# A gated ConvFFN on one core: the value half read from its banks, and the down projection moved between a and v

## The chip, the cores and the metric

The kernel runs on one core of a Trainium2 chip. The metric is the device time in microseconds (us), taken as the median of three runs. TensorE multiplies matrices (PE in the profile; PEld is its weight load), VectorE (DVE) and ScalarE (ACT) work element by element, GpSimd (POOL) here prepares weights, and SyncE (SP) issues the loads of weights. Each engine runs its own list of instructions in order, and the engines wait for each other through semaphores.

## The reference

One inference step of a two-layer backbone, over 128 context tokens and 1024 latent tokens (a grid of 16 rows by 64) with 1024 features. Each layer has a recurrent mixer and then this feed-forward part, which the change touches:

```python
def conv_ffn(xn, w_in, conv_w, conv_b, w_out, rows):
    a, v = _split(xn @ w_in, (D_FF, D_FF))          # D_FF = 2816
    if rows is None:
        a = dwconv_seq(a, conv_w[1])                # context: width 3
    else:
        a = dwconv_grid(a, conv_w, rows)            # latent grid: 3x3
    h = jax.nn.gelu(a + conv_b) * v
    return h @ w_out
```

All is in fp32. The kernel gets the precision from three matmuls for one: it splits each operand into an upper and a lower part (`xh`, `xl`; `wh`, `wl`; `hh`, `hl`) and adds upper by upper, upper by lower and lower by upper.

## The kernel before

Features lie on the partitions, tokens on the free axis: 1152 tokens, worked on in three groups `c` of 384. A *block* is one 128x1024 piece of weights. A projection block makes one 128-feature tile for all tokens: for each group c it runs 8 x 3 matmuls into bank `pj[c]`, 72 in all. D_FF is 22 such tiles, taken in `FP` = 11 *pairs* p, with t = 0, 1 in a pair: blocks a0, v0, a1, v1. The down projection of a pair is two blocks more: 24 groups of 6 matmuls, each into one of four banks `mb[0..3]`, which VectorE adds to `y` (line 2146).

Who does what for one tile t: ScalarE copies a from the banks into a padded grid (`pads`, lines 1577 to 1592), VectorE computes the convolution as 12 *taps* (`conv_tap`, line 2099: 9 over the latent grid, 3 small ones over the context), ScalarE applies the gelu (line 1604), VectorE multiplies by v (`value`, line 2118), ScalarE rounds the product to `hh` (`upper`, line 1608), VectorE forms the rest `hl` (`low`, line 2123). The value v itself is copied from the banks to `vv` in SBUF by ScalarE (`values`, line 1594), so that the banks are free as soon as they are copied.

TensorE may start a group c of any projection block when `pj_free[c]` says that the last content of that bank was taken, and a group of the down projection when `mb_free[i]` says that its bank was added. The last group of a block signals `w_used` in place of `pj_full` or `mb_full`.

The first pair stands ahead of the loop; turns 1 to 10 of the loop are alike: TensorE does a0, v0, a1, v1 of pair p and then the down projection of pair p-1. The down projection of pair 10 follows the loop (`down_last`). VectorE's turn: the products and lower parts left over from the pair before (`finish`), 12 taps of t=0, the product, 8 taps of t=1, then the 24 adds with the last four taps of t=1 between them. In the first pair it clears y (line 2190) in place of the adds.

Weights: SP loads block n into `raw[n % 2]` (line 599), GpSimd splits it (`wh`, then `wl`, lines 692 and 694; I call the two together a *split*) once TensorE has used block n-2. SP's queue also carries, in layer 0 only, loads of `ada_w` for the conditioning vectors; each is used by 8 small matmuls after a block (`ada(j)`), and has one buffer. The string given to `stream` (line 644) sets the order of loads: w a weight block, a a conditioning block. The order of the weight blocks in memory is set by `ffn_blocks` (line 2320). `PER` lists by how much each semaphore is raised in a turn of a loop.

Of the kernel before, what the change touches and what calls it, by code (L numbers as in the profile page):

```python
# [32 lines left out]
              'h_new': 2,  # L33
# [10 lines left out]
              'h_new': 2,  # L44
# [82 lines left out]
              'h_new': 2,  # L127
# [10 lines left out]
              'mb_full3': 4,  # L138
              'pj_full0': 4,
# [7 lines left out]
              'h_new': 2,  # L147
# [9 lines left out]
              'mb_full3': 4,  # L157
              'pj_full0': 4,
# [203 lines left out]
def build(nc, a):  # L362
# [10 lines left out]
    with ctx:  # L373
# [52 lines left out]
        vv = [sb(f"vv{t}", [128, T], scope=ffn_scope) for t in range(2)]  # L426
        sb("under_norm", [128, TG + KT * TG - 2 * T], scope=ffn_scope)
# [104 lines left out]
        def sems(names):  # L532
# [23 lines left out]
        conv_loaded, a_padded, conv_done, gelu_done, hh_ready, hl_ready, pads_clear, h_new = sems(  # L556
            "conv_loaded a_padded conv_done gelu_done hh_ready hl_ready pads_clear h_new")
# [33 lines left out]
        def _(sp):  # L591
# [52 lines left out]
            stream("ffn_b", FP - 1, "wawawawaww")  # L644
# [61 lines left out]
        def _(pe):  # L706
# [420 lines left out]
            def ffn(layer):  # L1127
# [7 lines left out]
                with n.loop(pe, f"pe.ffn{layer}", FP - 1):  # L1135
                    for j in range(4):
                        project_all(slot())
                        if with_ada:
                            ada(j)
                    down()  # L1140
# [70 lines left out]
        def _(act):  # L1211
# [365 lines left out]
            def pads(t, s, parts=range(3)):  # L1577

                for c in parts:
# [10 lines left out]
                if parts[-1] == 2:  # L1590
                    fn(tick[:, :], eps[:, :], COPY).then_inc(a_padded, 1)  # L1591
                    act.wait_ge(a_padded, n.next(a_padded))
# [6 lines left out]
            def down_read():  # L1599

                for s in range(2):
                    act.wait_ge(w_used[s], n.before(w_used[s]))
# [9 lines left out]
            def finish():  # L1612

                down_read()
                upper(0)
                upper(1)

            def pair(with_down):
                if with_down:
                    finish()  # L1620
                pads(0, slot())
                values(0, slot())
                s = slot()
                pads(1, s, range(1))
                gelu(0)
                pads(1, s, range(1, 3))
                values(1, slot())
                if with_down:
                    for _ in range(2):
                        n.next(w_used[slot()])  # L1630
# [778 lines left out]
```

## Time and profile before

| | |
|---|---|
| median of 3 runs | 3729.48 us (3724.38 to 3731.45) |
| the profiled execution | 3731.45 us, its span 3729.4 us |
| PE busy | 3386.2 us, 91% of the span |
| DVE busy | 1945.9 us, 52% |
| ACT busy | 796.5 us, 21% |
| POOL busy | 999.7 us, 27% |
| mean granted clock of TensorE | 0.937 of 2.4 GHz |
| taps over the grid (line 2116, 128x1024) | 591.6 us, 352 of them |
| adds to y (line 2146) | 260.0 us, 480 of them |
| copies of v (vv, line 1244) | 65.1 us, 132 of them |

The span is the time between the first and the last instruction of the profiled execution; the device time lies 2 us above it. The two ConvFFN phases run from about 1066 to 1960 us (layer 0) and from about 2838 to 3670 us (layer 1). A matmul of 384 columns is listed with 340 to 350 ns, but they overlap; one starts every 0.17 us at full clock, so that a projection block takes 12.5 us. In the down projection VectorE's adds come 1.055 us apart where nothing else stands between them, the time of a group. A load of `ada_w` lands 3.6 us after its issue, one of `raw` 3.3.

### The profile page before, as it was taken

The page shows a single profiled execution, that of the slowest core. Times are in us where ns is not written, and L with a number is a line of the kernel's source. Part 1 is how long each engine was busy: PE and PEld are TensorE (multiplying, and loading weights), DVE is VectorE, ACT ScalarE, POOL GpSimd, SP SyncE. Part 2 cuts the span into 40 slices and gives each one's busy share as a digit, 9 for nine tenths or more (in the row PEclk, how much of TensorE's full clock was granted, in tenths as well). Part 3 has the DMA queues.
Part 4 walks back from the last instruction along what each step waited for, and adds up shares of the span by engine and source line. Part 5 has one row for each costly group of instructions (what it writes and reads, how often), then busy time and mean ns, then how long its engine had stood idle before and what let it go on. Part 6 is the DMA issues. An engine that isn't in the chain of part 4 may idle for free. (4 is left out here: it accounts for less than half of the span.)

```text
span 3729.4 us, 49355 instructions
## 1 busy us (share of the span) xinstructions
PE 3386.2 (91%) x19579; PEld 3300.9 (89%) x19579; DVE 1945.9 (52%) x2395; ACT 796.5 (21%) x1513; POOL 999.7 (27%) x435
## 2 busy tenths in 40 slices
PE   8899999987989999999997988888698999999995
PEld 8788888986989999999997877777698999999995
DVE  1333332222277766666666233434327777777775
ACT  1433332112041111111112332332213111111110
POOL 1211111112213433433330211111122334344340
PEclk8899999988999999999998988989899999999998
DMA  4111111112311112111122101101231111111112
GB/s 165 42 47 55 55 58 58 54 66 94 111 64 66 59 67 73 68 62 56 56 96 80 33 26 39 41 25 41 79 114 41 39 41 39 45 39 45 39 39 102
DMA packets 86089, 225.58 MB, mean 60 GB/s; under 512 B 8000, under 2 KB 45120, under 8 KB 85872
## 3 DMA queue, kind: packets, MB, share of 16 engines
q1 hardware_dynamic: 44064, 163.16, 12.8%
q10 hardware_dynamic: 41936, 61.17, 4.8%
q8 instruction: 64, 1.05, 0.1%
q14 instruction: 25, 0.20, 0.0%
HBM read 193.89 MB, written 30.41 MB: 60 GB/s over the span
## 5 line engine op out<-in xcount | busy, mean ns | idle before, releaser
L711 PE MATMUL bank<-xh,wh 128*128 128x384 f32 x3888 | 1359.9, 350 | 89.2 <-DVE xl L2095 36.3
L711 PE MATMUL bank<-xl,wh 128*128 128x384 f32 x3888 | 1334.6, 343 | 0.0
L711 PE MATMUL bank<-xh,wl 128*128 128x384 f32 x3888 | 1332.0, 343 | 0.0
L692 POOL TENSOR_TENSOR wh<-raw,ones 128x1024 fp32r<-128x1024 f32 x206 | 437.3, 2123 | 2628.7 <-PE bank L711 1603.8
L711 PEld LDWEIGHTS bank<-xh,wh 128*128 128x128 f32 x3888 | 758.5, 195 | 118.6 <-issue 78.7
L711 PEld LDWEIGHTS bank<-xl,wh 128*128 128x128 f32 x3888 | 758.9, 195 | 0.5
L711 PEld LDWEIGHTS bank<-xh,wl 128*128 128x128 f32 x3888 | 756.8, 195 | 0.0
L2116 DVE SCALAR_TENSOR_TENSOR cc<-pad,cw,cc 128x1024 f32<-128x1024 f32 x352 | 591.6, 1681 | 11.8
L694 POOL TENSOR_TENSOR wl<-raw,wh 128x1024 fp32r<-128x1024 f32 x206 | 557.3, 2705 | 16.2
L711 PE MATMUL bank<-hh,wh 128*128 128x384 f32 x1056 | 362.7, 343 | 29.9 <-DVE hl L2126 16.2
L2146 DVE TENSOR_TENSOR y<-y,bank 128x384 f32<-128x384 f32 x480 | 260.0, 553 | 194.0 <-PE bank L711 187.8
L711 PE MATMUL bank<-hl,wh 128*128 128x384 f32 x1056 | 360.8, 342 | 0.0
L711 PE MATMUL bank<-hh,wl 128*128 128x384 f32 x1056 | 360.5, 341 | 0.0
L711 PEld LDWEIGHTS bank<-hh,wh 128*128 128x128 f32 x1056 | 201.5, 191 | 31.5 <-DVE hl L2126 16.8
L711 PEld LDWEIGHTS bank<-hl,wh 128*128 128x128 f32 x1056 | 201.6, 191 | 0.0
L711 PEld LDWEIGHTS bank<-hh,wl 128*128 128x128 f32 x1056 | 201.6, 191 | 0.0
L1244 ACT ACTIVATE vv<-bank 128x384 f32<-128x384 f32 x132 | 65.1, 493 | 522.1 <-PE bank L711 522.1
L711 PEld LDWEIGHTS bank<-cond,ada_w 128*128 128x128 f32 x1280 | 159.3, 199 | 13.7 <-DMA ada_w<-in_ada 13.7
L711 PE MATMUL bank<-cond,ada_w 128*128 128x2 f32 x1280 | 154.3, 251 | 13.3 <-DMA ada_w<-in_ada 13.3
L1784 DVE TENSOR_TENSOR diag<-bank,ident 128x384 f32<-128x384 f32 x24 | 13.4, 558 | 259.7 <-PE bank L711 259.5
L2114 DVE TENSOR_SCALAR cc<-pad,cw 128x1024 f32<-128x1024 f32 x44 | 56.2, 1278 | 176.8 <-ACT tick L1591 176.6
L711 PE MATMUL bank<-y 128*128 128x128 f32 x1152 | 144.8, 291 | 0.0
(232 smaller groups left out, 2786.6 us busy)
## 6 DMA issues: line engine op xcount, KB each, us to landing
raw<-in_w SPq DMA_DIRECT2D x206, 512.0 KB, 3.3
ada_w<-in_ada SPq DMA_DIRECT2D x80, 512.0 KB, 3.6
residual_scratch<-y ACTq DMA_DIRECT2D x9, 1536.0 KB, 5.6
xg<-residual_scratch ACTq DMA_DIRECT2D x9, 1536.0 KB, 7.9
xr<-mixer_scratch ACTq DMA_DIRECT2D x16, 576.0 KB, 3.8
front<-in_ada SPq DMA_DIRECT2D x16, 512.0 KB, 7.7
y<-in_x SPq DMA_DIRECT2D x1, 4608.0 KB, 19.6
mixer_scratch<-hout ACTq DMA_DIRECT2D x24, 192.0 KB, 1.9
```

Of the source, the lines that this page charges most:

```text
L692: nc.gpsimd.tensor_tensor(wh[s][:, :], raw[s][:, :], ones[:, 0:1].broadcast_to([128, 1024]), ALU.mult).then_inc(w_hi[s], 1)
L694: nc.gpsimd.tensor_tensor(wl[s][:, :], raw[s][:, :], wh[s][:, :].bitcast(f32), ALU.subtract).then_inc(w_ready[s], 1)
L711: return nc.tensor.matmul(out, lhsT, rhs, start=start, stop=stop)
L1244: fn(out, pj[c][0:out.shape[0], 0:TG], COPY, scale=scale).then_inc(pj_free[c], 1)
L1784: link(v.tensor_tensor(diag[:, :, :], g3(mb[GRAM_BANK[norm]][:, 0:TG]), chunk_row(ident[:, :], 3), ALU.mult))
L2114: link(v.tensor_scalar(dst, src, w, None, ALU.mult), done)
L2116: link(v.scalar_tensor_tensor(dst, src, w, dst, ALU.mult, ALU.add), done)
L2146: give(v.tensor_tensor(dst, dst, mb[i][:, 0:TG], ALU.add), mb_free[i])
```

## The change

The value half is no longer copied. VectorE multiplies by it where it lies: three products of 128x384 with `pj[c]` as second operand, each freeing its bank. The buffers `vv` and the semaphore `h_new` go. TensorE's order of blocks in a turn becomes a0, down(p-1), v0, a1, v1, and the same for the weights in memory and for SP's loads. VectorE's order becomes: the 24 adds with the 12 taps of t=0 between them, product and lower part of t=0, the 12 taps of t=1, product and lower part of t=1. ScalarE's becomes: pads 0, gelu 0, upper 0, pads 1, gelu 1, upper 1. In the first pair the clearing of y stands between the taps and the product of t=0.

```diff
@@ -423,8 +425,7 @@
-        vv = [sb(f"vv{t}", [128, T], scope=ffn_scope) for t in range(2)]
-        sb("under_norm", [128, TG + KT * TG - 2 * T], scope=ffn_scope)
+        sb("under_norm", [128, TG + KT * TG], scope=ffn_scope)
@@ -641,7 +642,7 @@
-            stream("ffn_b", FP - 1, "wawawawaww")
+            stream("ffn_b", FP - 1, "wawwwawawa")
@@ -1133,11 +1134,14 @@
                 with n.loop(pe, f"pe.ffn{layer}", FP - 1):
-                    for j in range(4):
+                    project_all(slot())
+                    if with_ada:
+                        ada(0)
+                    down()
+                    for j in range(1, 4):
                         project_all(slot())
                         if with_ada:
                             ada(j)
-                    down()
                 return down_last()
@@ -1587,48 +1591,37 @@
-            def values(t, s):
-
-                for c in range(3):
-                    evacuate(s, c, vv[t][:, tg(c)])
...
             def upper(t):
-                act.wait_ge(h_new, n.next(h_new))
+                act.wait_ge(pj_free[2], n.before(pj_free[2]))
                 fn(hh[:, t, :], cc[t][:, :], COPY).then_inc(hh_ready, 1)
...
             def pair(with_down):
-                if with_down:
-                    finish()
                 pads(0, slot())
-                values(0, slot())
-                s = slot()
-                pads(1, s, range(1))
-                gelu(0)
-                pads(1, s, range(1, 3))
-                values(1, slot())
                 if with_down:
                     for _ in range(2):
                         n.next(w_used[slot()])
+                gelu(0)
+                dve_takes(slot())
+                upper(0)
+                pads(1, slot())
                 gelu(1)
+                dve_takes(slot())
+                upper(1)
@@ -2115,13 +2107,13 @@
-            def value(t):
+            def value(t, s):
 
                 dve.wait_ge(gelu_done, n.next(gelu_done))
-                link(v.tensor_tensor(cc[t][:, :], cc[t][:, :], vv[t][:, :], ALU.mult), h_new)
-
-            def low(t):
-
+                for c in range(3):
+                    full_ = w_used[s] if c == 2 else pj_full[c]
+                    dve.wait_ge(full_, n.next(full_))
+                    give(v.tensor_tensor(cc[t][:, tg(c)], cc[t][:, tg(c)], pj[c][:, 0:TG], ALU.mult), pj_free[c])
                 dve.wait_ge(hh_ready, n.next(hh_ready))
                 link(v.tensor_tensor(hl[:, t, :], cc[t][:, :], hh[:, t, :].bitcast(f32), ALU.subtract), hl_ready)
@@ -2144,8 +2136,8 @@
-                            if j % 4 == 3 and j < 16:
-                                conv_tap(1, 8 + j // 4)
+                            if j % 2:
+                                conv_tap(0, j // 2)
@@ -2165,29 +2157,21 @@
             def pair(turn, with_down, column, saved=0):
-                if with_down:
-                    finish()
                 set_taps(turn)
-                for _ in range(4):
-                    act_takes(slot())
-                for tap in range(12):
-                    conv_tap(0, tap)
-                value(0)
-                for tap in range(8):
-                    conv_tap(1, tap)
+                act_takes(slot())
                 if with_down:
                     down()
                 else:
-                    for tap in range(8, 12):
-                        conv_tap(1, tap)
+                    for tap in range(12):
+                        conv_tap(0, tap)
                     dve.wait_ge(x_saved, saved)
                     link(v.memset(y[:, :, :], 0.0))
+                value(0, slot())
+                act_takes(slot())
+                for tap in range(12):
+                    conv_tap(1, tap)
+                value(1, slot())
                 if column is not None:
                     conditioning(column)
@@ -2330,9 +2313,10 @@
     for p in range(FP):
-        blocks += [a_(2 * p), v_(2 * p), a_(2 * p + 1), v_(2 * p + 1)]
+        blocks.append(a_(2 * p))
         if p:
             blocks += down(p - 1)
+        blocks += [v_(2 * p), a_(2 * p + 1), v_(2 * p + 1)]
```

How the instructions stand now is shown at three places of the loop of layer 1. First TensorE where block a0 ends, before the change: the next matmuls are those of v0, and they wait for a bank that ScalarE's pad copy frees.

```order
L711 MATMUL bank<-xh,wl 128x384
L727 REGISTER_ALU [waits w_ready1]
L711 MATMUL bank<-xh,wh 128x384 [waits pj_free0]
L711 MATMUL bank<-xl,wh 128x384
L711 MATMUL bank<-xh,wl 128x384
```

After the change the down projection follows a0, and it waits for `hl` of the pair before:

```order
L712 MATMUL bank<-xh,wl 128x384
L1083 ISA
L1091 ISA [waits w_ready1,hl_ready]
L712 MATMUL bank<-hh,wh 128x384 [waits mb_free0]
L712 MATMUL bank<-hl,wh 128x384
```

What moved: the two down blocks, from behind v1 to behind a0.

Second VectorE at the first adds of the down projection, before the change. The adds are the rows y<-y,bank, a tap is a row cc<-pad:

```order
L2146 TENSOR_TENSOR y<-y,bank 128x384 [waits mb_full0]
L1772 REGISTER_ALU
L2146 TENSOR_TENSOR y<-y,bank 128x384 [waits mb_full1]
L1772 REGISTER_ALU
L2146 TENSOR_TENSOR y<-y,bank 128x384 [waits mb_full2]
L1772 ISA
L2146 TENSOR_TENSOR y<-y,bank 128x384 [waits mb_full3]
L2116 SCALAR_TENSOR_TENSOR cc<-pad,cw,cc 128x1024
L1749 REGISTER_ALU
L1772 REGISTER_ALU [waits dve_order]
L2146 TENSOR_TENSOR y<-y,bank 128x384 [waits mb_full0]
```

After the change:

```order
L2138 TENSOR_TENSOR y<-y,bank 128x384 [waits mb_full0]
L1764 REGISTER_ALU
L2138 TENSOR_TENSOR y<-y,bank 128x384 [waits mb_full1]
L2104 ISA
L2106 TENSOR_SCALAR cc<-pad,cw 128x1024 [waits a_padded]
L1741 REGISTER_ALU
L1764 REGISTER_ALU [waits dve_order]
L2138 TENSOR_TENSOR y<-y,bank 128x384 [waits mb_full2]
L1764 ISA
L2138 TENSOR_TENSOR y<-y,bank 128x384 [waits mb_full3]
L2108 SCALAR_TENSOR_TENSOR cc<-pad,cw,cc 128x1024
```

What moved: a tap, now of t=0, stands behind each second add, where it stood behind each fourth.

Third VectorE around the product. Before the change (here of t=0) it is one instruction on `vv`, with the last taps of t=0 ahead of it and the taps of t=1 behind:

```order
L2116 SCALAR_TENSOR_TENSOR cc<-padc,cw,cc 128x128 [waits dve_order]
L1749 REGISTER_ALU
L2116 SCALAR_TENSOR_TENSOR cc<-padc,cw,cc 128x128 [waits dve_order]
L2121 TENSOR_TENSOR cc<-cc,vv 128x1152 [waits gelu_done,conv_done]
L2112 REGISTER_ALU [waits h_new]
L2114 TENSOR_SCALAR cc<-pad,cw 128x1024 [waits a_padded]
L1749 REGISTER_ALU
L2116 SCALAR_TENSOR_TENSOR cc<-pad,cw,cc 128x1024 [waits dve_order]
```

After the change, at the end of the turn (t=1), there are three, which read the banks:

```order
L2108 SCALAR_TENSOR_TENSOR cc<-padc,cw,cc 128x128 [waits dve_order]
L1741 REGISTER_ALU
L2108 SCALAR_TENSOR_TENSOR cc<-padc,cw,cc 128x128 [waits dve_order]
L2115 REGISTER_ALU [waits gelu_done,conv_done]
L2116 TENSOR_TENSOR cc<-cc,bank 128x384 [waits pj_full0]
L2116 TENSOR_TENSOR cc<-cc,bank 128x384 [waits pj_full1]
L2115 REGISTER_ALU
L2116 TENSOR_TENSOR cc<-cc,bank 128x384 [waits w_used1]
L2118 TENSOR_TENSOR hl<-cc,hh 128x1152 [waits hh_ready]
```

What moved: the bank's release. TensorE's next a0 waits for `pj_free0`, which the first of the three products now signals, behind all taps of t=1 and the gelu.

## Rows read from the trace of the kernel before

**Rows 1.** Stretches; us, busy time (instructions) of PE, PEld, DVE, ACT, POOL, PEclk.

```profile
1200.00:1600.00 400.00, 400.00 (x2413) 400.00 (x2412) 265.88 (x261) 51.23 (x96) 151.30 (x58) 1.00 0.19 66
```

**Rows 2.** TensorE's waits: us in total, times, longest.

```profile
PE bank L711 <- DVE hl L2126: 16.2, 2, 8.1
...
PE bank L711 <- ACT pad L1587: 11.3, 3, 7.8
```

**Rows 3.** Order of time, ScalarE, layer 1: start, duration, instruction, idle before.

```profile
3202.13 0.49 ACT L1587 ACTIVATE pad<-bank 128x384 f32<-128x384 f32 x1 [3.67 <-PE bank L711]
...
3214.61 0.49 ACT L1244 ACTIVATE vv<-bank 128x384 f32<-128x384 f32 x1 [3.67 <-PE bank L711]
```

**Rows 4.** Order of time, VectorE, the same stretch.

```profile
3221.09 0.74 DVE L2116 SCALAR_TENSOR_TENSOR cc<-padc,cw,cc 128x128 f32<-128x128 f32 x2
...
3223.22 1.36 DVE L2121 TENSOR_TENSOR cc<-cc,vv 128x1152 f32<-128x1152 f32 x1 [1.40 <-ACT cc L1606]
```

**Rows 5.** Order of time, GpSimd, the same stretch.

```profile
3202.17 1.89 POOL L692 TENSOR_TENSOR wh<-raw,ones 128x1024 fp32r<-128x1024 f32 x1 [7.05 <-PE bank L711]
3204.15 2.72 POOL L694 TENSOR_TENSOR wl<-raw,wh 128x1024 fp32r<-128x1024 f32 x1
...
3214.72 2.90 POOL L692 TENSOR_TENSOR wh<-raw,ones 128x1024 fp32r<-128x1024 f32 x1 [7.85 <-PE bank L711]
```

**Rows 6.** Order of time, ScalarE, a turn of layer 0.

```profile
1206.98 0.49 ACT L1587 ACTIVATE pad<-bank 128x384 f32<-128x384 f32 x1 [3.67 <-PE bank L711]
...
1221.24 0.49 ACT L1244 ACTIVATE vv<-bank 128x384 f32<-128x384 f32 x1 [3.67 <-PE bank L711]
```

**Rows 7.** Order of time, VectorE, the same turn of layer 0.

```profile
1207.59 0.75 DVE L2114 TENSOR_SCALAR cc<-pad,cw 128x1024 f32<-128x1024 f32 x1 [4.72 <-ACT tick L1591]
...
1222.80 0.74 DVE L2116 SCALAR_TENSOR_TENSOR cc<-padc,cw,cc 128x128 f32<-128x128 f32 x2
```

**Rows 8.** Stretches of 1 us around two ends of waits of TensorE.

```profile
884.00:885.00 1.00, 0.02 (x1) 0.00 (x0) 0.10 (x1) 0.77 (x1) 0.00 (x0) 1.00 0.94 369
...
886.00:887.00 1.00, 0.68 (x3) 0.69 (x4) 0.26 (x1) 0.33 (x1) 0.00 (x0) 0.74 0.00 0
...
889.00:890.00 1.00, 1.00 (x4) 0.62 (x3) 0.33 (x1) 0.00 (x0) 0.00 (x0) 0.55 0.30 120
...
2898.00:2899.00 1.00, 0.80 (x2) 0.80 (x3) 0.97 (x1) 1.00 (x4) 0.00 (x0) 0.50 0.00 0
...
2903.00:2904.00 1.00, 1.00 (x6) 1.00 (x5) 0.96 (x2) 0.00 (x0) 0.00 (x0) 0.62 0.00 0
```

**Rows 9.** VectorE's adds (line 2146) and taps in the down projection, by line and in time.

```profile
L2146 DVE TENSOR_TENSOR y<-y,bank x480: 545/554/556, 1170.2 to 3641.2; 128x384 f32<-128x384 f32 x160
...
1256.27 1.28 DVE L2116 SCALAR_TENSOR_TENSOR cc<-pad,cw,cc 128x1024 f32<-128x1024 f32 x1
1257.67 1.02 DVE L2146 TENSOR_TENSOR y<-y,bank 128x384 f32<-128x384 f32 x2
...
3244.27 1.88 DVE L2116 SCALAR_TENSOR_TENSOR cc<-pad,cw,cc 128x1024 f32<-128x1024 f32 x1
...
3252.72 1.62 DVE L2116 SCALAR_TENSOR_TENSOR cc<-padc,cw,cc 128x128 f32<-128x128 f32 x1
```

**Rows 10.** First pairs of layers 0 and 1, VectorE and ScalarE, order of time.

```profile
1083.50 0.74 DVE L2116 SCALAR_TENSOR_TENSOR cc<-padc,cw,cc 128x128 f32<-128x128 f32 x2
...
1081.77 0.49 ACT L1244 ACTIVATE vv<-bank 128x384 f32<-128x384 f32 x1 [3.67 <-PE bank L711]
...
2839.50 1.56 DVE L2114 TENSOR_SCALAR cc<-pad,cw 128x1024 f32<-128x1024 f32 x1 [1.33 <-ACT tick L1591]
...
2851.97 0.74 DVE L2116 SCALAR_TENSOR_TENSOR cc<-padc,cw,cc 128x128 f32<-128x128 f32 x2
...
2887.19 7.74 DVE L2190 MEMSET y<- 128x9216 f32 x1 [1.99 <-issue]
...
2853.03 0.49 ACT L1244 ACTIVATE vv<-bank 128x384 f32<-128x384 f32 x1 [3.67 <-PE bank L711]
```

More of the change, by code:

```diff
@@ L32 @@
               'conv_done': 2,
-              'h_new': 2,
               'pj_free0': 4,
@@ L43 @@
               'conv_done': 2,
-              'h_new': 2,
               'pj_free0': 4,
@@ L126 @@
               'gelu_done': 2,
-              'h_new': 2,
               'hh_ready': 2,
@@ L138 @@
               'mb_full3': 4,
+              'pj_free0': 2,
+              'pj_free1': 2,
+              'pj_free2': 2,
               'pj_full0': 4,
@@ L146 @@
               'gelu_done': 2,
-              'h_new': 2,
               'hh_ready': 2,
@@ L157 @@
               'mb_full3': 4,
+              'pj_free0': 2,
+              'pj_free1': 2,
+              'pj_free2': 2,
               'pj_full0': 4,
@@ L554, in build @@
         y_new, out_stored = sems("y_new out_stored")
-        conv_loaded, a_padded, conv_done, gelu_done, hh_ready, hl_ready, pads_clear, h_new = sems(
-            "conv_loaded a_padded conv_done gelu_done hh_ready hl_ready pads_clear h_new")
+        conv_loaded, a_padded, conv_done, gelu_done, hh_ready, hl_ready, pads_clear = sems(
+            "conv_loaded a_padded conv_done gelu_done hh_ready hl_ready pads_clear")
         mix_loaded, gates_logs, gates_rows, gates_exp, m_stored, cols_ready = sems(
@@ L1575, in project_out, with pads @@
                 return last_block
-            def pads(t, s, parts=range(3)):
-                for c in parts:
+            def pads(t, s):
+                for c in range(3):
                     job(s, c)
@@ L1589, in pads, with dve_takes @@
                     n.next(pj_free[c])
-                if parts[-1] == 2:
-                    fn(tick[:, :], eps[:, :], COPY).then_inc(a_padded, 1)
-                    act.wait_ge(a_padded, n.next(a_padded))
-            def values(t, s):
-                for c in range(3):
-                    evacuate(s, c, vv[t][:, tg(c)])
-            def down_read():
-                for s in range(2):
-                    act.wait_ge(w_used[s], n.before(w_used[s]))
+                fn(tick[:, :], eps[:, :], COPY).then_inc(a_padded, 1)
+                act.wait_ge(a_padded, n.next(a_padded))
+            def dve_takes(s):
+                for c in range(2):
+                    n.next(pj_full[c])
+                    n.next(pj_free[c])
+                n.next(w_used[s])
+                n.next(pj_free[2])
             def gelu(t):
@@ L2116, in conv_tap @@
                     link(v.scalar_tensor_tensor(dst, src, w, dst, ALU.mult, ALU.add), done)
-            def value(t):
+            def value(t, s):
                 dve.wait_ge(gelu_done, n.next(gelu_done))
-                link(v.tensor_tensor(cc[t][:, :], cc[t][:, :], vv[t][:, :], ALU.mult), h_new)
-            def low(t):
+                for c in range(3):
+                    full_ = w_used[s] if c == 2 else pj_full[c]
+                    dve.wait_ge(full_, n.next(full_))
+                    give(v.tensor_tensor(cc[t][:, tg(c)], cc[t][:, tg(c)], pj[c][:, 0:TG], ALU.mult), pj_free[c])
                 dve.wait_ge(hh_ready, n.next(hh_ready))
@@ L2166, in set_taps @@
                 link(v.tensor_copy(cw[:, :, :], conv[:, bass.ds(p * 2, 2), :]))
-            def finish():
-                value(1)
-                low(0)
-                low(1)
             def pair(turn, with_down, column, saved=0):
-                if with_down:
-                    finish()
                 set_taps(turn)
-                for _ in range(4):
-                    act_takes(slot())
-                for tap in range(12):
-                    conv_tap(0, tap)
-                value(0)
-                for tap in range(8):
-                    conv_tap(1, tap)
+                act_takes(slot())
                 if with_down:
@@ L2202, in ffn @@
                     pair(turn + 1, True, None if column is None else turn * 4 + 56)
-                finish()
                 return down_last()
```

4 lines of the change are left out of this document (removed).

## The prediction

> **What bounds the kernel now.** I read the stretches first, then the waits by engine, then one pair of blocks of the ConvFFN on each engine in order of time. In 400 us in the middle of layer 0's ConvFFN TensorE is busy for 400.00 us at full clock [rows 1]. VectorE is busy for 266 us there and ScalarE for 51. So in the two ConvFFN phases TensorE's own work is the time, and ScalarE's copies, which the change takes away, cost nothing. TensorE's only waits there are two of 8.1 us for `hl`, before the last down projection of each layer, and one of 7.8 us for `pad`, in layer 1's first pair [rows 2]. The question is therefore whether the new order lets another engine hold TensorE up, 20 turns of the loop over.
>
> **What is removed.** Six ScalarE copies of `vv` per pair, and a handshake. TensorE does not wait for them in a turn. Worth 0.
>
> **What is added, in the pair's end.** The banks of v are now freed by VectorE's product `cc*bank`, which stands behind the twelve taps and the gelu. In layer 1 the same chain, from the end of an a-block to the product, stands in the old trace for t=0. ScalarE starts the last pad copy at 3202.13 [rows 3]; VectorE's taps end at 3221.09 + 0.74 = 3221.83 and its product starts at 3223.22 [rows 4]. GpSimd's two splits, at 3202.17 and 3214.72, lie inside it [rows 5], as they will after the change: each is released by the end of a block, and again an a-block and a v-block end there. The v-block ends at 3214.61 (ScalarE's third copy starts then [rows 3]). For t=1 of the new order this is the end of the pair, and only the v-block stands beside the chain. The next a-block needs bank 0, free after the first third of the product: 3223.22 + 0.55 (an add of the same shape, one operand in a bank [rows 9]) + 0.10 for the signal - 3214.61 = 9.3 us of idle per pair. For t=0 the chain has the two down blocks and the v-block beside it, 38 us, and costs nothing.
>
> Layer 0 has conditioning matmuls after each block. From the last pad copy to the last v copy there are 1221.24 - 1206.98 = 14.26 us [rows 6] against 3214.61 - 3202.13 = 12.48 in layer 1, so 1.78 us for one group. The taps run from 1207.59 to 1222.80 + 0.74 = 1223.54 [rows 7], 15.95 us, as only one split meets them; the next waits for weights that queue behind the conditioning load on SP, before and after. From the end of the taps to the product are 3223.22 - 3221.83 = 1.39 us. TensorE restarts at 1223.54 + 1.39 + 0.65 = 1225.58; v and the group after it end at 1221.24 + 1.78 = 1223.02. Idle 2.5 us per pair.
>
> **The clock after these waits.** Layer 1's old wait of 7.8 us ends at 2898.20. The granted clock is still 0.50 there (1.2 GHz) and comes back to 2.4 GHz within the slice of 2903, which has 0.62 [rows 8]. That is 5.4 us at half speed after the restart, 2.7 us lost. A wait of 2.3 us (884.02 to 886.32) was followed by half speed up to 889.9: 0.74, 0.50, 0.50, 0.55 [rows 8], or 3.4 us and 1.7 us lost. So I take 9.3 + 2.7 = 12.0 us in layer 1 and 2.5 + 1.7 = 4.2 in layer 0; the bounds of the latter are 0 (other waits as short left the clock alone) and 2.7 for the clock. Ten turns each: 120 + 42 = 162 us.
>
> **What is moved: twelve taps in the down projection.** The old order put 4 taps into the 24 adds, three of them small; the new one puts all 12 of conv 0 there, one behind each second add. Spacings: add to add or to tap 0.48 us (two adds of 0.55 take 1.02), tap to add 1.40 (1256.27 to 1257.67) [rows 9]. So two adds and a tap take 2 x 0.48 + 1.40 = 2.36 us; TensorE makes two groups in 2.11 (one each 1.055 us). Pair by pair, beginning with the short first tap (0.75 us [rows 7]), VectorE is 2.55 us late at the 19th group. Four banks allow 3 x 1.055 - 0.55 = 2.6 us, so alone it would just fit. But GpSimd's split of the next weights falls in: it is released in the middle, when the first down block ends. Taps meeting a split took 1.88 us instead of 1.28, and a small one 1.62 for 0.35 [rows 9]; laid along the new order, wh costs 0.65 and wl 1.4, together 2.05 us. In layer 1 the split released by the a-block's end still runs when the first tap comes and costs another 1.4 by the time the slack of the first groups is used. Late by 2.55 + 2.05 = 4.6 less 2.6, TensorE stalls 2.0 us a turn in layer 0, and 3.4 in layer 1. Ten turns each: 54 us. Bounds: 0, if the taps keep up as the 4 did; 6 a turn (two splits, each costing the 3.0 us or so by which the taps in a row with two splits, 19.1 us, exceed those with hardly any, 13.2).
>
> The weights' own way is not longer: SP and GpSimd see the same blocks a block's time ahead, and the conditioning load that moved ahead of three weight loads has 12.5 us where a load takes 3.6.
>
> The Trainium skill, "SBUF — State Buffer", "Who interferes with whom", says a VectorE instruction with two SBUF inputs and a GpSimd one that reads SBUF exclude each other for the whole instruction, and that one with a single SBUF input is free of it. The adds and the new products have a bank as second input, and the adds never exceed 0.556 us here [rows 9]: the trace agrees. For the taps the rule speaks against the change, as it moves two-input instructions under a split; by it a split could cost its whole length, the second rival below.
>
> **First and last pairs.** In the first pair of a layer the clearing of y (7.74 us, 1.99 before it) now stands between conv 0 and the product. Layer 1: the taps end at 2851.97 + 0.74, then 9.73 and 0.1 + 0.65, so the bank is free at 2863.2; v ends at 2853.03 [rows 10]: 10.2 + 2.7 for the clock. The old 7.8 + 2.7 goes. Net +2.4. Layer 0: taps end 1084.24, bank free 1094.7; v and its group end at 1081.77 + 1.78 [rows 10]: 11.2 + 2.7 = +13.9, where nothing was lost before. The last pair: `hl` comes 1.6 (three products) + 1.3 (ScalarE's copy) + 1.5 (difference) = 4.4 us after the product starts; in layer 1 that is 13.0 us after v's end against 8.1, +4.9; in layer 0 6.3 and some 2 of a split, +0.2. Sum 21.4.
>
> **Sum.** 162 + 54 + 21.4 = 237 us. The profiled execution took 3731.45 us (span 3729.4, 2.05 around it), so 3969; it lies 2.0 above the median of 3729.48, from which I forecast 3967.
>
> **Rivals.**
> - VectorE keeps up within the down projection. For it: in the old order it idles 0.50 us at almost every add. Against: 2.36 is more than 2.11. Without the 54 us, 3915.
> - A split costs the taps its full length, 4.6 us (1.89 + 2.72 [rows 5]), instead of 2.05. For it: the small tap of 1.62 us, which waited out a whole wh. 2.55 x 20 = 51 more, 4020.
> - No split meets the taps of conv 1. In the first pair of layer 1 they take 13.2 us (2839.50 to 2852.71 [rows 10]), hardly disturbed. Then the wait falls to 0 in layer 0 and, with 19.1 - 13.2 = 5.9 us less, to 3.4 in layer 1, with 1.7 for the clock. 3969 - 42 - 69 = 3858. Against it: the splits are released by the ends of the same blocks.
> - The end of the pair hides the product. If taps, gelu and the first third of the product took less than the v-block (12.5 us against 21.7 now), only the old stall of layer 1's first pair would be left, and its end: faster, 3729.5 - 10.5 = 3719. It decides at 12.5 us; the least disturbed taps alone took 13.2. This needs VectorE to be much faster than any row.
>
> **How the numbers follow.** Chances: forecast 0.72, keeps up 0.12, full length 0.11, no split 0.03, hidden 0.01, and something between that ends within 0.2% (about 7 us, which a measurement of this kernel cannot tell from no change) 0.01. Within the forecast: +-20 for layer 0's clock, +-25 for the stall in the down phase, +-13 for the wait of layer 1. The range runs from just under the first rival to just over the second: 3900 to 4030. Faster 0.01, same 0.01, slower 0.98.
>
> **What will show it.** TensorE's waits must name VectorE's `cc<-cc,bank` line: ten of about 9 us, ten of 2.5 and two of 10 to 11. The clock must be 0.50 after them. A turn must grow by 12.0 + 3.4 = 15.4 us in layer 1 and by 4.2 + 2.0 = 6.2 in layer 0. In the down phase TensorE must wait 2 to 3.4 us a turn for the adds of y. ScalarE's copies of `vv` must be gone without effect. The prediction is wrong if TensorE is still busy throughout in the turns, or if the largest wait names another line, such as weights or the pad copies.

## The result: 6.5% slower, as the profile shows it

| | before | after |
|---|---|---|
| median of 4 runs | 3727.54 us (3724.38 to 3731.45) | 3972.55 us (3966.06 to 3973.50) |
| ratio, with its 95% interval | | 1.0653 (1.0637 to 1.0668) |
| mean granted clock | 0.937 | 0.918 |
| a turn of layer 0's loop (TensorE, mean of 8) | 82.41 us | 88.75 us |
| a turn of layer 1's loop | 75.27 us | 91.00 us |

The change costs 245 us. The twenty turns account for 10 x 6.34 + 10 x 15.73 = 221 us of it. All times are of the chip's usual state; one execution of e3 below, of 4470 us at a granted clock of 0.70, is left out.

On the page of the profile after, with line numbers of the new kernel, read the busy times and then the idle time at each row's end:

```profile
PE 3448.7 (87%) x19579; PEld 3332.8 (84%) x19579; DVE 1854.5 (47%) x2483; ACT 736.0 (19%) x1381; POOL 968.1 (24%) x435
...
L712 PE MATMUL bank<-xh,wh 128*128 128x384 f32 x3888 | 1378.2, 354 | 225.3 <-DVE cc L2116 141.7
...
L2108 DVE SCALAR_TENSOR_TENSOR cc<-pad,cw,cc 128x1024 f32<-128x1024 f32 x352 | 573.8, 1630 | 6.9
...
L2138 DVE TENSOR_TENSOR y<-y,bank 128x384 f32<-128x384 f32 x480 | 247.1, 551 | 278.1 <-PE bank L712 256.3
...
L2116 DVE TENSOR_TENSOR cc<-cc,bank 128x384 f32<-128x384 f32 x132 | 68.8, 551 | 217.9 <-PE bank L712 185.2
```

VectorE and ScalarE do less than before: 1854.5 us against 1945.9, and 736.0 against 796.5. TensorE is the engine that waits, and 141.7 us of its idle time ends with line 2116, the new product `cc*bank`. TensorE's waits, one by one (in total, times, longest):

```profile
PE bank L712 <- DVE cc L2116: 141.7, 22, 11.2
...
PE bank L712 <- DVE y L2138: 32.2, 30, 1.5
...
PE bank L712 <- DVE hl L2118: 22.7, 2, 12.8
...
PE bank L712 <- ACT pad L1591: 3.5, 2, 2.6
```

These lines answer to [rows 2]. The wait of 7.8 us for `pad` is gone (11.3 became 3.5) and the two for `hl` have grown from 16.2 to 22.7. The first line is new. Its 22 waits are ten of 9.22 to 9.33 us in layer 1 and ten of 2.70 to 2.78 in layer 0, one at the start of each turn of the loops, and one in each layer's first pair, 11.24 and 10.20.

The end of a turn of layer 1, in order of time (start, duration, instruction, idle before):

```profile
3133.34 0.49 ACT L1591 ACTIVATE pad<-bank 128x384 f32<-128x384 f32 x1 [3.67 <-PE bank L712]
...
3153.06 1.25 ACT L1607 ACTIVATE cc<-cc,cw 128x1152 f32<-128x1152 f32 x1 [19.13 <-DVE cc L2108]
...
3133.96 1.87 DVE L2106 TENSOR_SCALAR cc<-pad,cw 128x1024 f32<-128x1024 f32 x1 [9.88 <-ACT tick L1594]
...
3152.23 0.74 DVE L2108 SCALAR_TENSOR_TENSOR cc<-padc,cw,cc 128x128 f32<-128x128 f32 x2
3154.51 1.48 DVE L2116 TENSOR_TENSOR cc<-cc,bank 128x384 f32<-128x384 f32 x3 [1.54 <-ACT cc L1607]
...
3145.45 0.34 PE L712 MATMUL bank<-xh,wl 128*128 128x384 f32 x1
3155.11 0.69 PE L712 MATMUL bank<-xh,wh 128*128 128x384 f32 x1 [9.32 <-DVE cc L2116]
```

From the start of the last pad copy to the product are 3154.51 - 3133.34 = 21.17 us. The block v1, which alone stands beside that chain, is done at 3145.79. TensorE starts again 0.60 us after the product begins, when its first third has freed bank 0. Before, the same chain was 21.09 us long (3223.22 - 3202.13, [rows 3, 4]) and held nothing up, since `vv` had taken v out of the banks by then.

The clock around such waits (stretch; its length, then busy time of PE, PEld, DVE, ACT and POOL, the granted clock, DMA share, GB/s), first 400 us of layer 0, then an end of a turn in layer 0, with the row of its wait, and one in layer 1:

```profile
1200.00:1600.00 400.00, 383.40 (x2227) 379.82 (x2226) 222.76 (x265) 36.46 (x63) 129.10 (x55) 0.96 0.18 62
...
1301.00:1302.00 1.00, 0.00 (x0) 0.00 (x0) 0.50 (x2) 0.37 (x1) 0.00 (x0) 0.64 0.00 0
1303.59 0.69 PE L712 MATMUL bank<-xh,wh 128*128 128x384 f32 x1 [2.70 <-DVE cc L2116]
1308.00:1309.00 1.00, 1.00 (x7) 1.00 (x6) 0.83 (x1) 0.00 (x0) 0.92 (x2) 0.95 0.00 0
3147.00:3148.00 1.00, 0.00 (x0) 0.00 (x0) 0.96 (x2) 0.00 (x0) 1.00 (x1) 0.95 0.00 0
3155.00:3156.00 1.00, 0.89 (x3) 0.89 (x4) 0.99 (x3) 0.00 (x0) 0.00 (x0) 0.50 0.00 0
3158.00:3159.00 1.00, 1.00 (x7) 1.00 (x6) 0.58 (x1) 0.00 (x0) 0.00 (x0) 0.93 0.00 0
```

Where TensorE was busy 400.00 of 400 us at clock 1.00 [rows 1], it is busy 383.40 at 0.96. In this turn of layer 1 the clock falls to 0.50 (1.2 GHz) some 2.1 us into the wait and stays there for 3.0 us of work; over the ten turns that work at half speed lasts 3.0 to 6.0 us. In layer 0 it falls 0.4 us into the wait and stays there for some 4.5 us after the restart at 1303.59.

The rest of a turn is in the down projection. GpSimd, VectorE and TensorE in one of layer 1:

```profile
3081.02 2.40 POOL L695 TENSOR_TENSOR wl<-raw,wh 128x1024 fp32r<-128x1024 f32 x1
3091.90 1.90 POOL L693 TENSOR_TENSOR wh<-raw,ones 128x1024 fp32r<-128x1024 f32 x1 [8.48 <-PE bank L712]
3093.87 3.25 POOL L695 TENSOR_TENSOR wl<-raw,wh 128x1024 fp32r<-128x1024 f32 x1
...
3081.59 2.38 DVE L2106 TENSOR_SCALAR cc<-pad,cw 128x1024 f32<-128x1024 f32 x1
...
3092.04 2.84 DVE L2108 SCALAR_TENSOR_TENSOR cc<-pad,cw,cc 128x1024 f32<-128x1024 f32 x1
...
3095.93 2.26 DVE L2108 SCALAR_TENSOR_TENSOR cc<-pad,cw,cc 128x1024 f32<-128x1024 f32 x1
...
3099.26 1.28 DVE L2108 SCALAR_TENSOR_TENSOR cc<-pad,cw,cc 128x1024 f32<-128x1024 f32 x1
...
3095.61 0.45 PE L712 MATMUL bank<-hh,wh 128*128 128x384 f32 x1 [1.52 <-DVE y L2138]
...
3098.93 0.44 PE L712 MATMUL bank<-hh,wh 128*128 128x384 f32 x1 [0.94 <-DVE y L2138]
```

The split that the end of the first down block releases meets two taps, which take 2.84 and 2.26 us where the others take 1.28; TensorE runs out of free banks behind each. Read the starts and ends together. `wh` ends at 3093.80, and the tap that began under it ends at 3094.88, 1.08 later. `wl`, begun at 3093.87, takes 3.25 us, and 2.40 where no tap was beside it (3110.37); it ends at 3097.12, and the second tap 1.07 after that. The adds between, whose second input is a bank, keep their 0.55 us. So it looks as if a tap and a split's instruction take turns. This is the rule of the Trainium skill, "SBUF — State Buffer", "Who interferes with whom", that a VectorE instruction with two SBUF inputs and a reading GpSimd one shut each other out; by this trace the tap pays only for what is left of the split's instruction when it comes, (2.84 - 1.28) + (2.26 - 1.28) = 2.5 us, since the adds pass during the rest.

The first tap of the turn, which has one tile as input, is stretched as well: at 3081.59 it takes 2.38 us under `wl`, against 0.75 alone [rows 7], and ends 0.55 us after it. The prediction wrote that an instruction with a single SBUF input is free of a split; it left out the condition in the same section of the Trainium skill ("SBUF — State Buffer", "Who interferes with whom"), that the instruction be outside VectorE's 2-port modes. In which mode this tap ran, the trace does not show; what it shows free of the splits are the adds and products, with a bank as input.

In layer 0 the group of conditioning matmuls stands between a0 and the down projection. The same places there:

```profile
1320.52 2.41 POOL L695 TENSOR_TENSOR wl<-raw,wh 128x1024 fp32r<-128x1024 f32 x1
...
1322.80 0.75 DVE L2106 TENSOR_SCALAR cc<-pad,cw 128x1024 f32<-128x1024 f32 x1
...
1334.10 1.86 DVE L2108 SCALAR_TENSOR_TENSOR cc<-pad,cw,cc 128x1024 f32<-128x1024 f32 x1
...
1337.02 2.29 DVE L2108 SCALAR_TENSOR_TENSOR cc<-pad,cw,cc 128x1024 f32<-128x1024 f32 x1
```

The first tap comes when the first split is all but over and loses nothing, where it loses 2.38 - 0.75 = 1.63 us in layer 1. The second split, whose `wh` begins at 1332.94, is met 1.16 us later instead of 0.14 us, and costs (1.86 - 1.28) + (2.29 - 1.28) = 1.6 us instead of 2.5.

### The profile page after: what moved, and what is told of

Read it like the earlier page. It is cut to its first block and busy times, and to the rows that moved or that the text cites. A ratio compares the mean times of both kernels' runs of the same rounds, so it can differ in the third digit from the quotient of the medians.

```text
span 3966.6 us, 49337 instructions
## 1 busy us (share of the span) xinstructions
PE 3448.7 (87%) x19579; PEld 3332.8 (84%) x19579; DVE 1854.5 (47%) x2483; ACT 736.0 (19%) x1381; POOL 968.1 (24%) x435
## 5 line engine op out<-in xcount | busy, mean ns | idle before, releaser
L712 PE MATMUL bank<-xh,wh 128*128 128x384 f32 x3888 | 1378.2, 354 | 225.3 <-DVE cc L2116 141.7
L712 PE MATMUL bank<-xl,wh 128*128 128x384 f32 x3888 | 1350.3, 347 | 0.0
L712 PE MATMUL bank<-xh,wl 128*128 128x384 f32 x3888 | 1346.1, 346 | 0.0
L693 POOL TENSOR_TENSOR wh<-raw,ones 128x1024 fp32r<-128x1024 f32 x206 | 420.2, 2040 | 2893.2 <-PE bank L712 1831.6
L712 PEld LDWEIGHTS bank<-xh,wh 128*128 128x128 f32 x3888 | 771.6, 198 | 258.5 <-DVE cc L2116 124.4
L2108 DVE SCALAR_TENSOR_TENSOR cc<-pad,cw,cc 128x1024 f32<-128x1024 f32 x352 | 573.8, 1630 | 6.9
L695 POOL TENSOR_TENSOR wl<-raw,wh 128x1024 fp32r<-128x1024 f32 x206 | 542.8, 2635 | 16.2
L712 PE MATMUL bank<-hh,wh 128*128 128x384 f32 x1056 | 373.0, 353 | 69.8 <-DVE y L2138 32.2
L2138 DVE TENSOR_TENSOR y<-y,bank 128x384 f32<-128x384 f32 x480 | 247.1, 551 | 278.1 <-PE bank L712 256.3
L1607 ACT ACTIVATE cc<-cc,cw 128x1152 f32<-128x1152 f32 x44 | 55.3, 1258 | 1002.4 <-DVE cc L2108 1002.4
L2116 DVE TENSOR_TENSOR cc<-cc,bank 128x384 f32<-128x384 f32 x132 | 68.8, 551 | 217.9 <-PE bank L712 185.2
L712 PE MATMUL bank<-y 128*128 128x128 f32 x1152 | 142.0, 287 | 0.0
```

Source lines behind the costliest of these rows:

```text
L693: nc.gpsimd.tensor_tensor(wh[s][:, :], raw[s][:, :], ones[:, 0:1].broadcast_to([128, 1024]), ALU.mult).then_inc(w_hi[s], 1)
L695: nc.gpsimd.tensor_tensor(wl[s][:, :], raw[s][:, :], wh[s][:, :].bitcast(f32), ALU.subtract).then_inc(w_ready[s], 1)
L712: return nc.tensor.matmul(out, lhsT, rhs, start=start, stop=stop)
L1607: fn(cc[t][:, :], cc[t][:, :], ACT.Gelu_apprx_tanh, bias=cw[:, t, 9:10]).then_inc(gelu_done, 1)
L2108: link(v.scalar_tensor_tensor(dst, src, w, dst, ALU.mult, ALU.add), done)
L2116: give(v.tensor_tensor(cc[t][:, tg(c)], cc[t][:, tg(c)], pj[c][:, 0:TG], ALU.mult), pj_free[c])
```

## The experiments

Two readings of the trace were to be told apart. In the first, the time is the direct read at the end of a turn (wait and clock), and the taps in the down projection add a smaller stall. In the other, VectorE has become too slow as such, through the splits that meet its taps, and both waits are that.

**The new order with v copied again (e1).** ScalarE's copies and `vv` are back, everything else is as after the change.

```diff
+            def values(t, s):
+                for c in range(3):
+                    evacuate(s, c, vv[t][:, tg(c)])
...
-                for c in range(3):
-                    full_ = w_used[s] if c == 2 else pj_full[c]
-                    dve.wait_ge(full_, n.next(full_))
-                    give(v.tensor_tensor(cc[t][:, tg(c)], cc[t][:, tg(c)], pj[c][:, 0:TG], ALU.mult), pj_free[c])
+                act_takes(s)
+                link(v.tensor_tensor(cc[t][:, :], cc[t][:, :], vv[t][:, :], ALU.mult), h_new)
```

> The changed kernel with one part undone: ScalarE again copies v from the banks to vv, and VectorE multiplies from there. The order of the blocks and of the taps stays new. Theory (the wait of the next a0 is the bank that the product frees): the waits of 9.3 us (layer 1) and 2.7 us (layer 0) vanish with the half-speed clock behind them, 10 x (9.3 + 2.65) + 10 x (2.7 + 2.2), and so do the two waits in the first pairs (11.2 and 10.2, each with 2.7 for the clock). In layer 1 hl becomes ready 13.0 us after v's end, against 12.5 us of a0, so some 0.5 us a turn comes back. About 3972 - 120 - 49 - 27 + 5 = 3781 us; the stalls in the down projection stay. Rival (the chain of taps itself bounds the turn, through hl, wherever v lies): the wait moves to the down projection and the time stays near 3970.

Measured: 3766.9 us, ratio to before 1.0113 (1.0096 to 1.0129). No wait on the product is left. TensorE's waits:

```profile
PE bank L719 <- DVE hl L2120: 26.1, 12, 12.6
PE bank L719 <- DVE y L2140: 21.6, 30, 1.0
```

A turn takes 83.8 us in layer 0 and 78.24 in layer 1. So taking the direct read out of the new order gives 3972.6 - 3766.9 = 206 us of the 245 back, and the order alone costs 39. The time is 14 us less than I expected, and 13 of them lie in layer 1's turns, for which the expectation comes to 91.00 - 11.95 + 0.5 = 79.55 us. The turns are 1.4 and 3.0 us longer than before, where the prediction had 2.0 and 3.4 for the stall.

**Half the taps moved out of the down projection (e2).**

```diff
-                            if j % 2:
-                                conv_tap(0, j // 2)
+                            if j % 4 == 3:
+                                conv_tap(0, j // 4)
...
                     down()
+                    for tap in range(6, 12):
+                        conv_tap(0, tap)
```

> The changed kernel with 6 of the 12 taps of t=0 in the down projection (one behind each fourth add) and 6 behind it, beside v0. Theory: VectorE then keeps up with the down projection, whose stall goes (measured 3.7 us a turn in layer 1, 1.4 in layer 0), and the taps behind it, with the gelu 8 to 10 us, end before v0 does at 12.5: 3972 - 51 = 3921 us, with the waits of 9.3 and 2.7 us unchanged. Rival (what VectorE does not do in the down projection comes back as a late product of t=0): 3960 to 3975.

Measured: 3913.22 us, ratio 1.0498 (1.0481 to 1.0516); 59 us less than after the change and 8 less than I expected. The 22 waits on the product stay (142.0 us), the waits for `y` in the loops are gone, and a turn takes 87.39 us in layer 0 and 86.99 in layer 1: 1.36 and 4.01 less. VectorE in a down projection of layer 1 and behind it:

```profile
3074.39 2.61 DVE L2108 SCALAR_TENSOR_TENSOR cc<-pad,cw,cc 128x1024 f32<-128x1024 f32 x1
3077.13 1.95 DVE L2138 TENSOR_TENSOR y<-y,bank 128x384 f32<-128x384 f32 x4
...
3087.06 8.53 DVE L2108 SCALAR_TENSOR_TENSOR cc<-pad,cw,cc 128x1024 f32<-128x1024 f32 x4
```

A tap is blocked by the split as before (2.61 us); now four adds run together behind it, and the late start is made up before the banks run out. The six taps left over run beside block v0 and cost nothing. The stall is a matter of how close the taps stand, and it is worth 54 us in the turns (10 x 5.37).

**GpSimd's splits nearly taken away (e3).** In GpSimd's loop only 8 of the 1024 columns of each block are split; the rest of `wh` and `wl` keeps the first blocks' values, so this kernel leaves most of the weights' preparation out.

```diff
-                    split(s)
+                    split(s, 8)
```

> The changed kernel with GpSimd's split of the weights left out in the loop but for 8 columns of 1024, so all later matmuls use weights of the first two blocks; every wait and every other instruction stays. Theory (a split that runs beside the taps blocks them): in layer 1 the wait at the turn's end falls from 9.3 to about 3 us (taps 12.5 to 13.2 us instead of 19.1) and the stall in the down projection from 3.7 to 0 to 0.5; in layer 0 the wait of 2.7 us goes, with its clock, and the stall of 1.4. A turn of layer 1 takes about 81 us instead of 91, one of layer 0 82.5 instead of 88.75; in all about 3800 us. Rival (the length of the taps is VectorE's own): turns and time as in the changed kernel, 3972.

Measured: 3730.01 us (median of nine), ratio 1.0005 (0.9995 to 1.0015). I had expected 3800. The taps, by line, and the only kind of wait left at the end of a turn of layer 1, with the clock around it; the last row is the restart at 3097.10 behind another such wait:

```profile
L2108 DVE SCALAR_TENSOR_TENSOR cc<-pad,cw,cc 128x1024 f32<-128x1024 f32 x352 | 451.5, 1283 | 6.9
...
2938.81 0.69 PE L712 MATMUL bank<-xh,wh 128*128 128x384 f32 x1 [2.73 <-DVE cc L2116]
...
2938.00:2939.00 1.00, 0.19 (x1) 0.19 (x2) 0.80 (x2) 0.01 (x1) 0.00 (x0) 0.74 0.93 287
2941.00:2942.00 1.00, 1.00 (x5) 1.00 (x4) 1.00 (x1) 0.00 (x0) 0.00 (x0) 0.55 0.00 0
3097.00:3098.00 1.00, 0.90 (x5) 0.90 (x6) 0.98 (x3) 0.00 (x0) 0.00 (x0) 1.00 0.85 344
```

A tap takes 1283 ns on the mean instead of 1630. Layer 0's wait is gone (82.4 us a turn), layer 1's is 2.73 us instead of 9.32 (78.4 a turn), and the down projection does not stall. The clock fell at only two of the ten waits, this one and the first; the other eight kept 1.00 throughout. The splits thus carry 6.6 of the 9.3 us of each wait in layer 1, and all of the stall. The second reading has this much to it: the direct read is dear because the taps before it are stretched. It does not rule out the first, since e1 removes the waits with the splits in place: either cure is enough for most of the time. The 242 us less than after the change do not come from the turns alone, though. These give 10 x 12.6 + 10 x 6.35 = 190. The stage before layer 0's ConvFFN is 18.5 us shorter (it begins at 1033.3 instead of 1051.8), which I had not counted at all; the first and last pairs give 18 (waits of 7.69 for 11.24 and 9.52 for 10.20, 2.74 and 6.25 for 9.83 and 12.83). Of the 16 us left, 13 lie in the stage between the two ConvFFNs (841.0 us instead of 854.4). So this run compares with after only turn by turn, and it does not say that the splits cost the kernel before nothing.

**Work for TensorE in the wait (e4).** 48 matmuls whose result nobody uses stand behind v1 in each turn of layer 1.

```diff
+                    for _ in range(0 if with_ada else 48):
+                        mm(mb[4][:, 128:512], xh[:, 0, 0:128], xh[:, 0, 0:TG])
```

> The changed kernel with 48 matmuls of 384 columns into an unused bank behind v1 in each turn of layer 1 (8.3 us of work that no one reads), laid into the wait of 9.3 us. Theory (about 2.65 us a turn is lost to the half-speed clock behind that wait): the wait itself stays where it is and the clock stays at 1.00, so 10 x 2.65 = 26 us less, 3946 us. Rival (the clock costs nothing here, since the next wait would take up what it loses): 3972.

Measured: 3950.64 us, ratio 1.0599 (1.0581 to 1.0617), 22 us less than after, where I had expected 26. The wait and the clock at the end of a turn:

```profile
3065.66 0.45 PE L712 MATMUL bank<-xh,wh 128*128 128x384 f32 x1 [1.08 <-DVE cc L2118]
...
3064.00:3065.00 1.00, 0.57 (x4) 0.25 (x2) 0.00 (x0) 0.86 (x1) 0.00 (x0) 1.00 0.99 373
3065.00:3066.00 1.00, 0.34 (x2) 0.35 (x3) 0.95 (x3) 0.00 (x0) 0.00 (x0) 1.00 0.24 94
```

The wait that is left is 1.08 us and the clock stays at 1.00 through it. The bank comes free no earlier. A turn of layer 1 takes 89.0 us instead of 91.0. So the clock's share is 2.0 (by the turns) to 2.2 us (by the medians) a turn, on top of the 9.32 us of the wait itself, which the 48 matmuls fill but do not shorten.

**The direct read in the old order (e5).** From the kernel before: no `vv`, three products on the banks, for t=1 behind add 21 of the down projection.

```diff
-                link(v.tensor_tensor(cc[t][:, :], cc[t][:, :], vv[t][:, :], ALU.mult), h_new)
+                for c in range(3):
+                    full_ = w_used[s] if c == 2 else pj_full[c]
+                    dve.wait_ge(full_, n.next(full_))
+                    ins = v.tensor_tensor(cc[t][:, tg(c)], cc[t][:, tg(c)], pj[c][:, 0:TG], ALU.mult)
+                    give(ins, pj_free[c])
+                dve.wait_ge(pj_free[2], n.before(pj_free[2]))
+                link(v.tensor_copy(tickv[:, :], eps[:, :]), h_new)
...
+                            if j == 20:
+                                value(1, vslot)
```

> The kernel before with one part of the change alone: VectorE multiplies by v out of its banks (and frees them), but the blocks stay in the order a0, v0, a1, v1, down and the taps where they were. Theory (the bank is held until taps, gelu and product are done, so whichever tile has nothing of TensorE's put between its a and the next user of its banks pays 9.3 us in layer 1 and 2.7 in layer 0, with the clock behind): here the down projection covers t=1 and the wait falls on t=0, before a1. There is no stall in the down projection, and the stall of 7.8 us in layer 1's first pair goes, as the product of t=1 no longer stands behind the clearing of y. About 3727 + 120 + 49 + 11 - 10 = 3897 us. Rival (the order of the blocks is what costs; reading the banks alone is free): 3717 to 3730.

Measured: 3910.51 us, ratio 1.0486 (1.0472 to 1.0500), 14 us above what I expected. TensorE's waits:

```profile
PE bank L715 <- DVE cc L2129: 142.9, 24, 9.7
```

The same wait is there, of 9.45 us a turn in layer 1 and 2.8 to 3.0 in layer 0; it now stands ahead of a1, behind v0, instead of at the end. Its place follows the block v whose tap chain is not covered. The new order moved the waits from t=0 to t=1 and made none of them go.

Alone, the direct read costs 3910.51 - 3728.95 = 182 us and the order 39 (e1), in sum 221 and not 245. Both runs lose the old wait of 7.8 us for `pad` with its 2.7 us of clock, and the sum counts that gain twice; the other 14 us are not located.

**v in banks of its own (e6).** After the change, but the v blocks go to `mb[0..2]`, the banks of the down projection, which are idle then, so `pj` is free for the next a.

```diff
-                    give(v.tensor_tensor(cc[t][:, tg(c)], cc[t][:, tg(c)], pj[c][:, 0:TG], ALU.mult), pj_free[c])
+                    give(v.tensor_tensor(cc[t][:, tg(c)], cc[t][:, tg(c)], mb[c][:, 0:TG], ALU.mult), mb_free[c])
```

> The changed kernel with v0 and v1 projected into the banks mb[0..2] instead of pj[0..2]; VectorE still multiplies out of the banks, no copy. The next a-block then has banks of its own. Theory (the cost is which bank is held, not the reading from a bank): as with the copy restored (3767 measured), 3760 to 3770 us; the waits of 9.3 and 2.7 us are gone, the stall in the down projection (some 2.9 and 1.4 us a turn) stays. Rival (VectorE's product on banks costs by itself, or the wait only moves on to hl): 3800 or more.

Measured: 3774.5 us, ratio 1.0123 (1.0108 to 1.0139), 198 us less than after and 4.5 above the 3760 to 3770 that I expected. The waits that answer to those of e1:

```profile
PE bank L721 <- DVE hl L2139: 27.5, 11, 12.8
PE bank L721 <- DVE y L2159: 24.2, 30, 1.5
```

No copy was brought back, and the waits at the end of a turn are gone. So it is not reading a bank from VectorE that costs, but that the bank read is the one that TensorE needs next. One wait on the product stays, 5.7 us in layer 1's first pair, where v1 needs the banks of v0.

**Clearing y earlier in the kernel before (e7).** The 7.8 us for `pad` in [rows 2] came from the clearing of y between conv 1 and the next pair [rows 10]. Here it stands behind conv 0's taps, where the product of t=0 is not urgent.

```diff
                 for tap in range(12):
                     conv_tap(0, tap)
+                if not with_down:
+                    dve.wait_ge(x_saved, saved)
+                    link(v.memset(y[:, :, :], 0.0))
                 value(0)
...
-                    dve.wait_ge(x_saved, saved)
-                    link(v.memset(y[:, :, :], 0.0))
```

> The kernel before with one move: in the first pair of a layer y is cleared between the taps of t=0 and its product instead of behind the taps of t=1. Theory: the stall of 7.8 us in layer 1's first pair (ScalarE's pad copies wait behind its copy to hh, which waits for the product of t=1 behind the clearing) goes with its 2.7 us of clock: 3727.5 - 10.5 = 3717 us. Rival (the product of t=0 becomes as late and stalls instead): 3727.

Measured: 3719.62 us (3717.63 to 3722.25, 11 runs), ratio 0.9975 (0.9966 to 0.9984). It is the fastest kernel of the study. Of TensorE's waits for `hl` and `pad` in [rows 2] these are left:

```profile
PE bank L711 <- DVE hl L2126: 16.2, 2, 8.1
...
PE bank L711 <- ACT pad L1587: 3.5, 2, 2.6
```

The 9.3 us gained are the wait of 7.8 and part of the 2.7 that I gave its clock.

**All remedies on the new order (e8).** The banks of e6, the taps of e2, and the clearing behind the product of t=0.

```diff
-                            if j % 2:
-                                conv_tap(0, j // 2)
+                            if j % 4 == 3:
+                                conv_tap(0, j // 4)
...
+                value(0, slot())
+                if not with_down:
                     dve.wait_ge(x_saved, saved)
                     link(v.memset(y[:, :, :], 0.0))
-                value(0, slot())
```

> The changed kernel with all three repairs: v in the banks mb[0..2], 6 taps in the down projection and 6 behind it, y cleared behind the product of t=0. Theory: from the 3767 us of the copy, the down projection's stalls go (2.9 x 10 + 1.4 x 10 = 43), and nothing else is left but the longer wait for hl ahead of the last down projections: 3724 us, within 5 us of the kernel before. Rival (the taps behind the down projection delay the product of t=0 so that v1 has to wait for bank mb[0]): 3740 or more.

Measured: 3747.39 us (3736.01 to 3748.64, 5 runs), ratio 1.0044 (1.0030 to 1.0058), 23 us above what I expected. That is where the rival put it, but no wait on a bank of v is in the trace, so the rival's reason is not it. Layer 1's first pair, on VectorE and TensorE:

```profile
2865.01 7.74 DVE L2194 MEMSET y<- 128x9216 f32 x1 [1.99 <-issue]
2872.78 2.12 DVE L2127 TENSOR_SCALAR cc<-pad,cw 128x1024 f32<-128x1024 f32 x1
2874.94 16.19 DVE L2129 SCALAR_TENSOR_TENSOR cc<-pad,cw,cc 128x1024 f32<-128x1024 f32 x8
...
2897.87 0.68 PE L721 MATMUL bank<-hh,wh 128*128 128x384 f32 x1 [13.07 <-DVE hl L2139]
```

The clearing now pushes the taps of t=1 back to 2872.78, eight of them take 16.19 us (10.2 at 1.28 each), and the first down projection comes right behind the pair's a0: TensorE waits 13.07 us for `hl`. Layer 0 has the same in small: TensorE waits 6.01 us ahead of conditioning matmuls for an instruction of VectorE that stands behind `hl` there. Each turn of layer 1 keeps a wait of 0.53 us for `hl`. With the turn at 76.05 us in layer 1 the loop itself is nearly as before (75.27); the new order leaves no slack for the lower part of t=1, where the old one had a whole turn for it.

## Why the prediction was right, and where its steps were off

- **Bound.** TensorE's own work was the time, and every microsecond of the 221 in the turns is TensorE idle or slowed. The removed copies gave nothing, as forecast: ScalarE does 60 us less and no turn is shorter.
- **End of a turn in layer 1.** Forecast 9.3 + 2.7; measured 9.32, and 2.0 to 2.2 for the clock (e4). The chain was 21.17 us long where the old one, from which it was read, had 21.09. The 0.10 us for the signal stood on no row; the restart came 0.60 us after the product's start, where 0.55 + 0.10 was forecast. The clock term was oversized by 0.5 or more: it was taken from one wait, after which half speed lasted 5.6 us (2903.76 - 2898.20 by [rows 8]; the prediction wrote 5.4); it lasts 3 to 6 here.
- **End of a turn in layer 0.** Forecast 2.5 + 1.7; measured 2.70 to 2.78, and 6.34 - 1.36 - 2.7 = 2.3 for the clock, which is half of the 4.5 us at half speed in the trace. Both were undersized, the clock by 0.6.
- **Taps in the down projection.** This step had the right mechanism and wrong sizes. Forecast 3.4 us in layer 1 and 2.0 in layer 0; e2 measured 4.01 and 1.36. The sum of both was 54 us, and is 54, but that is luck: one error is +0.6 and the other -0.6. In layer 1 the second split cost 2.5 us instead of 2.05, and the first 1.63 instead of 1.4; with these the forecast's own sum gives 2.55 + 2.5 + 1.6 - 2.6 = 4.1. In layer 0 the second split cost 1.6 and the first nothing, as forecast: 2.55 + 1.6 - 2.6 = 1.5. The sign "TensorE must wait 2 to 3.4 us a turn for the adds of y" was missed: the waits are 0.76 us in layer 0 and 2.46 in layer 1 (32.2 us over 30, less ten of 0.76). The rest is that TensorE then goes at VectorE's pace, two groups in 2.34 us (3101.27 - 3098.93) instead of 2.11; in the trace that is no wait, but a matmul that starts 0.30 us after the one before (3101.27 - 3100.97) instead of 0.17.
- **First and last pairs.** The first pairs wait 11.24 and 10.20 us, forecast 11.2 and 10.2. The last `hl` of layer 1 waits 12.83, forecast 13.0; that of layer 0 waits 9.83 against 8.3, so "+0.2" should have been +1.8. I had added 2 us of a split to taps that already held one; e3, without splits, has 2.74 there, so the splits weigh 7.1 in all.
- **Sum.** Forecast 237, measured 245: 5 of the 8 us in the turns, 3 outside. The sum is nearer than its steps were, since the stall's errors cancel over the two layers and the clock's (0.5 to 0.7 too much in layer 1, 0.6 too little in layer 0) nearly do.
- **Rivals.** "VectorE keeps up" fell with e2, which is 59 us faster for taking the stall away. "A split costs its full length" would have made the down projection's part 105 us instead of 54; the trace shows 2.5 us for the second split in layer 1 and 1.6 in layer 0. "No split meets conv 1's taps" did not happen, and e3, which makes it so, shows that I had priced it wrongly: its turns gain 190 us where I had 42 + 69 = 111, for I had left the down projection's stall in (54 us) and put 1.7 us of clock behind waits of which eight in ten kept 1.00. "The product is hidden" fell: with the splits gone it is hidden in layer 0, but still 2.73 us late in layer 1.

## What to carry to other kernels

Before you let a consumer read a bank in place, write down the whole chain between the end of the matmuls and that read, and put beside it the block that the tensor engine has before it needs the same bank; the difference is idle time each turn, and the clock adds a quarter to it in layer 1 here and nearly doubles it in layer 0. A cheap copy on an engine with 20% load is what buys the slack, and spare banks buy it as well (e6), while a new order of the same blocks only moves the wait to the block whose chain is uncovered (e5). If two engines share the memory, read each chain's length with and without the other's instructions in it: the twelve taps took 13 us or 19.

## What the runs showed of the hardware

- A wait of 2.7 us can cost nearly as much clock as one of 9.3: 2.3 us lost in each turn of layer 0 and 2.0 to 2.2 in layer 1. It need not: of e3's ten waits of 2.70 to 2.74 us in layer 1, eight kept 1.00 throughout, and two had 0.50 for some 3 us around or behind the restart. Layer 0's waits stand behind 16 conditioning matmuls of two columns and had 0.50 ten times out of ten; e3's stand right behind full matmuls. That this is the reason was not tried, and it cannot be the whole of it, since e3's ten waits have the same work before them.
- 48 matmuls without use kept the clock at 1.00 and gave 2.0 to 2.2 us a turn back.
- A tap and a split's instruction seem to take turns, in both directions (taps 2.84 and 2.26 us instead of 1.28, `wl` 3.25 instead of 2.40), and products or adds with one operand in a bank took 0.55 us throughout. A tap with a single tile as input is stretched too (2.38 us instead of 0.75).
- Each of the 20 clearings of y in the ten kernels has 1.99 us of idle before it, wherever it stands ([rows 10], and e8 at 2865.01); the profile names another engine for it at one of them only, in e1.
